# Eight groups in the first modulation, weights in blocks of two row tiles, inputs ahead of the branch, 70 fills on the idle cores

## What was changed

`PIECES` = 8 groups of 256 channels take the place of the 4 groups of 512, with 4 "m" blocks for each, and a block now holds 4 row tiles of 128 by 2 x 256 columns. The first eight weight units each hold two row tiles by both of the first two chunks, and a new function `pair` multiplies them. TensorE takes two modulation blocks before the first tile of the input is turned, makes the first group's columns after four of eight turns, and works on the pair of the group before while a group's row is copied. The transfers of the parameters, of the first half of the input, of the constants and of the sinks are issued ahead of the branch on `role`. `IDLE_FILLS` goes from 85 to 70. The context core's gated units are spread differently over its conv tiles; for the latent cores that order is as it was.

```diff
-M_PER = KT // 2
-PLAN = "m" * 10 + ("ww" + "m" * 8) * 2 + "ww" + "m" * 6 + "ww"
-PLAN += "waa" * 12
+PIECES, M_PER = 8, KT // 4
+PLAN = "m" * 8 + "wmmmm" * 6 + "waaw"
+PLAN += "w" + "waa" * 11
...
-IDLE_FILLS = 85
+IDLE_FILLS = 70
...
-            sp.dma_start(par[:], params).then_inc(par_in, 16)
-            for t in range(kd.sets):
-                sp.dma_start(xs[:, t], x_seq[t * P:(t + 1) * P]).then_inc(xs_in[t], 16)
-            sp.dma_start(const[:], consts).then_inc(const_in, 16)
-            sp.dma_start(sink[:, 0:A_HEADS], sinks.broadcast_to([P, A_HEADS])).then_inc(sink_in, 16)
+            if not kd.ctx:
+                sp.dma_start(xs[:, 1], x_seq[P:]).then_inc(xs_in[1], 16)
...
+            def pair(u):
+
+                vectors_to(u)
+                for part in range(2):
+                    n = 2 * u + part
+                    wait_lo(pe, n)
+                    pe.wait_ge(h_ready, n + 1)
+                    for c in range(2):
+                        cols = slice(c * N, (c + 1) * N)
+                        wh, wl = w_hi[:, hi_slot(n), cols], half_of(w_lo, W_LOADS[u], n)[:, cols]
+                        for t in range(kd.sets):
+                            out = acc_of(kd, c, t)[0]
+                            xh, xl = tokens_of(c, n, t)
+                            pe.matmul(out, xh, wh, start=(n == 0), stop=False)
+                            pe.matmul(out, xh, wl, start=False, stop=False)
+                            end = pe.matmul(out, xl, wh, start=False, stop=(n == KT - 1))
+                    end.then_inc(w_used, 1)
...
+            vectors(2)
             pe.wait_ge(const_in, 16)
...
-                vectors(i + 1)
+
+            turn_x(0)
+            turn_x(1)
+            vectors(3)
+            turn_x(2)
+            turn_x(3)
+            vectors(M_PER)
             pe.wait_ge(picks_ready, 1)
-            for g in range(GROUPS):
+            columns("mod", 0, 0, pick_sum[:])
+            for i in range(4, KT // 2):
+                turn_x(i)
+                vectors(M_PER + i - 3)
+            for g in range(1, PIECES):
                 vectors(M_PER * (g + 1))
+                pair(g - 1)
                 columns("mod", g, g, pick_sum[:])
-                vectors_to(2 * g)
-                unit(2 * g)
-                unit(2 * g + 1)
+            pair(PIECES - 1)
...
-            for g in range(GROUPS):
-                feed(2 * g)
+            for g in range(PIECES):
                 copies_to(g + 1)
-                bank = bank_of("mod", g)[:, 0:8].rearrange("p (k a) -> p a k", a=2)
-                make_shift(0, bank[:, 0], 4 * g, 4)
-                make_gain(0, bank[:, 1], 4 * g, 4).then_inc(free("mod", g), 1)
+                feed(g)
+                bank = bank_of("mod", g)
+                make_shift(0, bank[:, 0:2], 2 * g, 2)
+                make_gain(0, bank[:, 2:4], 2 * g, 2).then_inc(free("mod", g), 1)
...
         def _(sp):
+            sp.dma_start(par[:], params).then_inc(par_in, 16)
+            sp.dma_start(xs[:, 0], x_seq[0:P]).then_inc(xs_in[0], 16)
+            sp.dma_start(const[:], consts).then_inc(const_in, 16)
+            sp.dma_start(sink[:, 0:A_HEADS], sinks.broadcast_to([P, A_HEADS])).then_inc(sink_in, 16)
             mine = sp.value_load(role, min_val=IDLE, max_val=LATENT)
+            with sp.If(mine == IDLE):
+                for landed in (par_in, xs_in[0], const_in, sink_in):
+                    sp.wait_ge(landed, 16)
```

More of the change, by code:

```diff
@@ L66 @@
 PLAN_COUNTS = {kind: PLAN.count(kind) for kind in "mwa"}
-assert PLAN_COUNTS == {"m": M_PER * GROUPS, "w": W_UNITS, "a": A_END}, PLAN_COUNTS
-VECTORS = GROUPS + 4
-V_GATE0, V_SCALE1, V_SHIFT1, V_GATE1 = range(GROUPS, VECTORS)
+assert PLAN_COUNTS == {"m": M_PER * PIECES, "w": W_UNITS, "a": A_END}, PLAN_COUNTS
+VECTORS = PIECES + 4
+V_GATE0, V_SCALE1, V_SHIFT1, V_GATE1 = range(PIECES, VECTORS)
 REP = 32
 SIDES = 3
-IDLE_FILLS = 85
+IDLE_FILLS = 70
 def vector_end(q):
-    return M_PER * (q + 1) if q < GROUPS else M_PER * GROUPS + KT * (q - GROUPS + 1)
+    return M_PER * (q + 1) if q < PIECES else M_PER * PIECES + KT * (q - PIECES + 1)
 def blocks_before(u):
@@ L112, in side_uses @@
 def side_uses(kd):
-    uses = [("x", i) for i in range(KT // 2)] + [("mod", g) for g in range(GROUPS)]
+    uses = [("x", i) for i in range(4)] + [("mod", 0)] + [("x", i) for i in range(4, KT // 2)]
+    uses += [("mod", g) for g in range(1, PIECES)]
     uses += [] if kd.ctx else [("ck", i) for i in range(3)]
@@ L204, in hybrid_trunk @@
         pick_of = sb("pick_of", [P, 4])
-        pick_sum = sb("pick_sum", [P, 2])
+        pick_sum = sb("pick_sum", [P, 1])
         par = sb("params", [P, PC_END])
@@ L288, in chunk_done @@
             elif c < C_KB + 1:
-                u = 2 * (GROUPS - 1) + c
+                u = 2 * GROUPS - 1
             else:
@@ L330, in feed @@
                         elif old == "a":
-                            sp.wait_ge(vec_used, M_PER * GROUPS + n + 1)
+                            sp.wait_ge(vec_used, M_PER * PIECES + n + 1)
                         else:
@@ L410, in vectors @@
                     for j in range(4):
-                        t = 2 * (b - start) + j // 2 if kind == "m" else b - start
+                        t = 4 * (b - start) + j if kind == "m" else b - start
                         end = pe.matmul(vec_acc[REP * j:REP * (j + 1)], cs_cols[:, t], raw[:, i % RAW, j * N:(j + 1) * N],
@@ L428, in unit @@
                 g, first = u % GROUPS, u % GROUPS == 0
[L429 to L432, removed]
+                if C_O <= c < C_GLU or c >= C_P:
+                    base = U_O if C_O <= c < C_GLU else U_P
+                    g, c = (u - base) // 4, base // GROUPS + (u - base) % 4
                     first = g == 0
@@ L446, in unit @@
                         kt = UNIT_KT * g + HALF_KT * part + i
-                        if c == C_KVA:
-                            pe.wait_ge(h_ready, kt + 1)
-                        elif C_O <= c < C_GLU:
+                        if C_O <= c < C_GLU:
                             pe.wait_ge(y_ready, kt + 1)
@@ L492, in tensor_program, with turn_x @@
             pe.wait_ge(diag_ready, kd.sets)
-            for i in range(KT // 2):
+            def turn_x(i):
                 bank = fill("x", i)
@@ L707, in scalar_program, with store_x @@
             seq = kd.sets * P
-            for i in range(KT // 2):
+            def store_x(i):
                 bank = bank_of("x", i)
@@ L711, in scalar_program @@
                                ACT.Copy).then_inc(free("x", i), 1)
-            for g in range(GROUPS):
-                for f in range(4 * g, 4 * g + 4):
+            for i in range(6):
+                store_x(i)
+            for g in range(PIECES):
+                for f in range(2 * g, 2 * g + 2):
                     act.wait_ge(h_full, f + 1)
@@ L717, in scalar_program @@
                                    ACT.Copy).then_inc(hh_ready, 1)
-                feed(2 * g + 2)
+                if g == 0:
+                    store_x(6)
+                    store_x(7)
+                feed(g + 1)
             feed(9)
@@ L928, in copies_to @@
                     if q:
-                        name, i = ((("mod", q - 1) if q <= GROUPS else
+                        name, i = ((("mod", q - 1) if q <= PIECES else
                                     (("gate0", 3), ("scale1", 0), ("shift1", 0))[q - V_SCALE1]))
@@ L967, in vector_program @@
                 dve.memset(pick_of[row, j:j + 1], 1.0)
-                dve.memset(pick_sum[row, j % 2:j % 2 + 1], 1.0)
+                dve.memset(pick_sum[row], 1.0)
             dve.drain().then_inc(picks_ready, 1)
@@ L1166, in conv_tile @@
                     dve.drain().then_inc(conv_done, 1)
[L1168 to L1173, removed]
+            u_after, z_after = ((0, 3, 6, 9), (11, 13, 14)) if kd.ctx else ((0, 4, 8, 12), (14, 15, 16))
+            for f in range(KT + 1):
+                if f in u_after:
+                    glu(u_after.index(f))
+                if f in z_after:
+                    i = z_after.index(f)
+                    silu_gate(C_CZ + i, 8 + i, z_gate[:, i * N:(i + 1) * N])
+                if f < KT:
+                    conv_tile(f)
             def over_tiles(bank, n):
@@ L1346 @@
     qa, kva, qb, kb, vb, z = np.split(w0, np.cumsum([1024, 512, 1024, 1024, 1024]), axis=1)
-    parts = [units_of(np.concatenate([kva, kb[:, 0:N]], axis=1), True)]
+    first = np.stack([kva, kb[:, 0:N]], axis=1).reshape(2 * GROUPS, HALF_KT, P, 2 * N)
+    parts = [first.transpose(0, 2, 1, 3).reshape(-1, P, UNIT_KT * N)]
     parts += [units_of(a) for a in (kb[:, N:], vb, z, qa, qb)] + [units_of(attn_w_out[0], True)]
@@ L1352 @@
     weights = np.ascontiguousarray(np.concatenate(parts, axis=0))
-    mods = ada_w[0][:, 0:2 * D].reshape(M_PER, 2, P, 2, GROUPS, N).transpose(4, 0, 2, 1, 3, 5)
-    mods = np.ascontiguousarray(mods.reshape(GROUPS * M_PER, P, UNIT_KT * N))
```

(2 more changed lines are left out.)

## The program it belongs to

```python
for layer in range(DEPTH):                       # DEPTH = 2
    shift, scale, gate = modulation(c, ada_w[layer], ada_b[layer])   # silu(c) @ w + b, split in three
    h = rms_norm(x, norm_g[layer]) * (1 + scale) + shift
    if layer % 2 == 0:   # qa, ka, va, qb, kb, vb, z = split(h @ w_in); two attentions; (o * silu(z)) @ w_out
        out = attn_mixer(...)
    else:                # a, g, z = split(h @ w_in); conv over 31 tokens; layer norm; silu; times silu(z); @ w_out
        out = conv_mixer(...)
    x = x + gate * out
return rms_norm(x, final_g)
```

## Baseline

| | before |
|---|---|
| time, median of 3 runs | 752.55 us (752.38 to 752.58) |
| the profiled execution's own time | 752.54 us |
| its longest span (core 3 and core 7) | 751.0 us |
| spans of the working cores 0, 2, 4, 6 | 711.1, 717.0, 716.1, 717.4 us |
| VectorE busy on the slowest core | 585.2 us, 85 instructions |
| matmul (PE) busy on core 6 | 649.8 us |
| moved by core 6's transfers | 247.21 MB, mean 345 GB/s |

### Profiler output for the unedited kernel

How to read it: one execution, slowest core, us unless ns; L and a number is a source line. 1 busy time by engine, 2 the same in 40 slices (tenths; PEclk the granted TensorE clock), 3 DMA queues, 4 the chain that set the end, 5 groups by cost and what they waited for, 6 DMA issues and landing times.

```text
span 751.0 us, 228 instructions; the slowest of 8 cores (711.1 to 751.0 us)
## 1 busy us (share of the span) xinstructions
DVE 585.2 (78%) x85; POOL 0.2 (0%) x4
## 2 busy tenths in 40 slices
DVE  6777888877887877888887788887788887788884
POOL 0000000000000000000000000000000000000000
DMA  0000000000000000000000000000000000000000
GB/s 7 0 0 0 0 0 0 0 0 0 0 0 0 0 0 0 0 0 0 0 0 0 0 0 0 0 0 0 0 0 0 0 0 0 0 0 0 0 0 2
DMA packets 18, 0.18 MB, mean 0 GB/s; under 512 B 0, under 2 KB 0, under 8 KB 0
## 3 DMA queue, kind: packets, MB, share of 16 engines
HBM read 0.00 MB, written 0.00 MB: 0 GB/s over the span
## 4 chain that ended last, share of the span: by engine, by line
DVEq 98%; issue 1%
DVEq L1260 97%; DVEq L1256 0%; DVEq L1257 0%
## 5 line engine op out<-in xcount | busy, mean ns | idle before, releaser
L1259 DVE MEMSET w_raw<- 128x8192 f32 x85 | 585.2, 6885 | 156.9 <-issue 156.9
L1383 POOL MEMSET const-bfloat16-1.0<- 128x1 bf16 x1 | 0.1, 101 | 0.0
L1383 POOL MEMSET const-uint8-127<- 128x1 uint8 x1 | 0.1, 101 | 0.0
L1383 POOL MEMSET const-float32-0.0<- 128x1 f32 x1 | 0.1, 98 | 0.2 <-issue 0.2
L1383 POOL MEMSET const-float32-1.0<- 128x1 f32 x1 | 0.1, 98 | 0.0
```

Of the source, the lines that this page charges most:

```text
L1259: dve.memset(raw[:, 0:4], 0.0)
L1383: nc = _bacc.Bacc("TRN2", target_bir_lowering=False, num_devices=1, dynamic_dma_scratch_size=64)
```

## A guess before measuring

The idle cores' fills were taken to bound the kernel and, with fifteen fewer, the working cores: 717.4 - 8 - 3 + 0.5 + 1.5 = 708.4 us. Predicted was 708 us, range 702 to 715 us.

## Measured

The kernel now needs 4.4% less time.

The time fell from 752.57 us to 719.03 us (ratio 0.9556, 95% interval 0.954 to 0.9573). 708 us with a range of 702 to 715 us had been predicted: the direction was right, and the size was 33.5 us where 44.5 us had been forecast. The 11 us that were to come from the working cores did not come.

A forecast was written before the change was run, and what follows sets the result against it.

The forecast's parts named there:

- 11 us that were to come from the working cores: Working cores, first 150 us: about 8 us from smaller groups filling the transfer hole, 3 us from transfers issued early.
- 15 x 8.73 = 131 us off the idle cores: Idle cores: fifteen fewer fills at 8.73 us each end them near 620 us; working cores then set 718.9 us.
- the 8 us from the first stage: Working cores, first modulation's end: half-size groups win back about 8 us of a 9.7 us hole in weight transfers.
- what comes earlier there stays earlier: Working cores, 150 to 200 us: TensorE is busy 50.0 of 50 us, so time won before is kept.
- 3 us of the early inputs: Working cores, first 10 us: five small transfers ahead of the branch win about a third of 8 nearly empty us.
- 0.5 us for the extra copies and columns: Working cores, first modulation: four more rounds of vector copy and columns were to cost 0.5 us.
- a lower granted clock on the working cores: Core 6: its granted clock, 0.974, might fall with more and smaller bursts, keeping the time near 716 us.

## Afterwards

### Why the prediction was right in direction and 11 us off in size

**The cause of the measured gain is the number of fills.** The kernel's time is that of its slowest core, and that was a core that does nothing but fill a buffer. With 70 fills for 85 as the only edit, the kernel before took 719.26 us; the whole change took 719.03 us; before it was 752.57 us. The idle cores were the last to end, at 751.0 us, while the slowest working core had long ended at 717.4 us. The step of the prediction that read this (15 x 8.73 = 131 us off the idle cores, then the latent cores set the end, 718.9 us if they do not change) was right within half a microsecond of both measured times.

**The step that failed is the 8 us from the first stage.** It was said that the first 150 us are bound by the transfers, that the transfers' hole at 130 to 150 us is the tail of the last group, and that smaller groups would fill it. The share of the transfers before the change does stand near 1.0 until 130 us, and core 4 took 12.8 us for each five blocks, close to the 12.5 us of their transfers; but that was read off the old order and says nothing of how long a round of the new order takes on TensorE. After the change a group is a serial round on TensorE of mostly 13.86 us, more than the 12.5 us of its five blocks: 3.6 us of modulation matmuls, 2.16 us of standing still until VectorE has copied the row and split the unit, 7.3 us for the pair's 24 matmuls with some at the lower clock, and 0.8 us of columns. Halving the groups doubled the number of these standstills: TensorE waited for splits four times and 14.8 us on core 4 before, eight times and 17.3 us after. The hole in the transfers moved to 140 to 160 us and kept its size (9.9 us, before 9.7 us). With the early inputs taken back out, the change took 722.48 us, 3.2 us more than the fills alone; in the mean of the latent cores' spans it was 2.0 us more. So the term was not a gain of 8 us but a loss of 2 to 3 us.

Two things make the round longer than the transfers, and the sum had neither. One is the standstill. The other is the clock: a round on core 6 with the same 2.16 us of standing still, but with a granted clock of 1.00, took 12.26 us, and the rounds with 0.88 took 13.8 to 13.9 us. That the standstills bring the lower clock about is possible, but no run here sets one apart from the other. Nor was the hole a matter of the round alone: with the low part of a unit made ahead of the row's copy the rounds took 12.57 us in the mean, and the hole on core 6 was still 8.5 us.

That TensorE's round is on the path was shown from both sides. With the split put ahead of the copy the kernel took 715.91 us, 3.1 us less; on core 4 six rounds were 7.8 us shorter, 1.5 us of it by shorter waits and the rest by matmuls at a higher granted clock. With two more copies ahead of each split it took 737.11 us, 18.1 us more; on core 6 the span grew by 18.2 us, 12.2 us of it by longer waits and most of the rest by a lower granted clock.

The step "what comes earlier there stays earlier" was right in the main. In the profiled executions of these two kernels the start of the next stage moved by 4.0 to 18.7 us on the latent cores, and the span moved with it within 0.8 us, except on core 4 with the split ahead of the copy: there 10.1 us at the start of the next stage became 6.6 us at the end. There was only little that came earlier with the change itself: 1.5 and 1.6 us on cores 2 and 6, and on core 4 it came 3.1 us later.

**The 3 us of the early inputs were about right in size, partly by luck.** With the inputs behind the branch the changed kernel took 722.48 us (718.82 to 724.82), with them ahead 719.03 us: 3.5 us in the medians, and 3.1 us in the mean of the latent cores' spans. Four transfers went ahead of the branch, not the five of the prediction, and "a third of 8 us" had no row behind it. It was not seen that the branch would end later. VectorE's first instruction came at 12.2 to 13.4 us on the latent cores, against 7.3 to 7.7 us with the inputs behind the branch, and the first weights were issued 0.8 to 1.1 us later, too; yet the first modulation matmul started 1.2 to 3.5 us earlier.

**The 0.5 us for the extra copies and columns was too small.** It left out what waits behind a copy: the split, and TensorE behind the split. Only putting the split ahead of the copy took 3.1 us off the time.

The risk that was named, a lower granted clock on the working cores, did not come true over the whole span: the mean granted clock of core 6 was 0.977 after and 0.974 before, and with the fills alone the latent cores had 0.970 to 0.972. Within the rounds it stood at 0.88 and cost 1.6 us in each.

### What to carry to other kernels

Look at the spans of all cores first: a core without work of its own can set the time, and then a constant is worth more than any restructuring of the cores that work. Before a serial chain is cut into more and smaller pieces, add up one round on the busiest engine with its standstills, price it at the granted clock that such rounds have had, and compare it with what the transfers take for the same round; a transfer share of 1.0 does not say that the new round will keep up. On an in-order engine, put what another engine waits for ahead of what is not needed until later.

### What the hardware showed that was not expected

- With transfers issued ahead of the branch, the engines came out of it later, by very different amounts. On the context core the first modulation block was issued at 8.93 us with four early transfers in flight and at 4.49 us without them, while VectorE there began at 4.00 us against 3.42 us; on the latent cores VectorE began at 12.2 to 13.4 us against 7.3 to 7.7 us. The cause is open: the read of `role`, or the fetch of the instructions behind the branch, may have waited behind the data. The Trainium skill, "Runtime: NRT & Kernel Launch", section "Instruction fetch mechanics", says that an engine's sequencer fetches its next instructions through a DMA queue of its own; no run here shows where those fetches waited.
- Four cores that fill a buffer of 4 MB over and over cost the working cores nothing that can be seen: with fills until 751 us the latent cores spanned 715.1 to 719.0 us, with the same code and fills until about 620 us 713.6 to 718.1 us.
- More waiting on TensorE went with a loss greater than its length. With two more copies ahead of each split, 12.2 us more of waiting on core 6 went with 18.2 us more of span; the matmuls from the last columns to the next stage, the same work, took 28.3 us at a granted clock of 0.88 in place of 25.0 us at 1.00.
